# SiLU of the experts from PSUM with its limit behind it, and a new order of the input stage and of head 0

## What was changed

Experts: ScalarE takes SiLU straight from PSUM, unlimited, and the limit of the gate becomes a minimum with GATE_LIMIT = 1.702 x 7 x sigmoid(1.702 x 7) in the glu operation; the linear half gets its + 1 through a row of ones in the bias matmul, so that its limits are 8 and -6. Input stage: the parameter rows are loaded by ScalarE's queue and transposed behind the first tile of x, each tile gets its root and scale by itself, and the transposes go into eight banks (in the order XT_BANK; the last column goes into bank 1, when the parameters have left it). Head 0: the gates of heads 0 and 1 ahead of piece 0, those of heads 2 and 3 behind piece 1; the log-sigmoid, scans, differences and products of head 0 ahead of the rest; pieces 6 to 11 and their splits later; SiLU of r of head 0 as one operation after the norm's root. The two new functions gla_differences and gla_decayed hold the operations that gla_dve had in its two loops, unchanged but for their waits in head 0.

```diff
...
+GATE_LIMIT = ALPHA * LIMIT / (1.0 + math.exp(-ALPHA * LIMIT))
 CAP = 96
...
             elif kind == "v":
+                if i == 1:
+                    act.wait_ge(scan_ok, 4 + 2 * HEADS)
                 op = nc.scalar.activation(v_w[i][:, j, :], src, ACT.Copy)
...
+                    act.wait_ge(scan_ok, 4 + 4)
+                op = nc.scalar.activation(r_w[i % 2][:, j, :], src, ACT.Silu if i else ACT.Copy)
             elif kind == "z":
...
+        XT_BANK = (6, 7, 4, 5, 2, 3, 0, 1)
...
-        HEAD_PIECES = ({"start": (8, 9), "score": (), "kd": (), 0: (), 1: (10,), "end": (11,)},
+        HEAD_PIECES = ({"start": (), "score": (6,), "kd": (7,), 0: (8,), 1: (9,), "end": (10, 11)},
...
                 pe.wait_ge(st_ok, h * 6)
+            else:
+                pe.wait_ge(cum_v, 4)
             for d in range(2):
...
             pe.wait_ge(kd_ok, h * 2 + 2)
-            if h == 0:
-                pe.wait_ge(cum_v, 4)
...
             at_step = HEAD_PIECES[h]
-            gla_exps(act, h, 0)
-            gla_exps(act, h, 1)
-            if h == 0:
-                takes(act, (6, 7))
+            if h:
+                gla_exps(act, h, 0)
+                gla_exps(act, h, 1)
...
             nc.scalar.activation(stat[:, 24:28], stat[:, 20:24], ACT.Sqrt).then_inc(o_sq, 1)
+            if h == 0:
+                act.wait_ge(pc_taken, 8)
+                nc.scalar.activation(r0, r0, ACT.Silu).then_inc(gate_a, 1)
             if h < HEADS - 1:
                 takes(act, at_step["end"])
...
-        HEAD_SPLITS = ({"d0": (), "d1": (10, 11), "scan": (12, 13), "loop": (), "after": (14,), "o": (15,)},
+        HEAD_SPLITS = ({"d0": (), "d1": (6, 7), "scan": (8, 9), "loop": (10,), "after": (11, 12, 13), "o": (14, 15)},
...
+
         def gla_dve(v, h):
             splits = HEAD_SPLITS[h]
+            if h:
+                gla_differences(v, h, 0)
+                gla_differences(v, h, 1)
+                v.wait_ge(pc_taken, N_HEAD[h] + 2)
             for d in range(2):
...
                 split_low(v, n)
-            v.wait_ge(pc_taken, N_HEAD[h] + (8 if h % 2 == 0 else 4))
+            if h:
+                v.wait_ge(pc_taken, N_HEAD[h] + (8 if h % 2 == 0 else 4))
+            else:
+                v.wait_ge(gate_a, 7)
...
         def gla_scalar(act):
+            pr = par_rows
...
+            act.wait_ge(zeroed, 5)
+            nc.scalar.activation(stat[:, 63:64], stat[:, 62:63], ACT.Sqrt).then_inc(x_sq, 1)
             for t in range(NT):
                 act.wait_ge(x_in[t], 16)
-                if t:
-                    act.wait_ge(x_sq, t)
+                act.wait_ge(x_sq, 2 * t + 1)
                 nc.scalar.activation(junk, xw3[:, t, :], ACT.Square, accum_out=stat[:, t:t + 1]).then_inc(x_sq, 1)
-            act.wait_ge(x_ms, 1)
-            nc.scalar.activation(stat[:, 8:8 + NT], stat[:, 4:4 + NT], ACT.Sqrt).then_inc(x_sq, 1)
+                act.wait_ge(x_sq, 2 * t + 2)
+                nc.scalar.activation(stat[:, 8 + t:9 + t], stat[:, t:t + 1], ACT.Sqrt, scale=1.0 / D, bias=stat[:, 62:63]).then_inc(x_sq, 1)
             act.wait_ge(small_in, 48)
-            act.wait_ge(zeroed, 4)
             nc.scalar.activation(ws_high[:, :], ws_raw, ACT.Copy).then_inc(ws_hi, 1)
-            split_high(act, 0)
-            split_high(act, 1)
             act.wait_ge(par_ok, 2)
             for c in range(NK):
                 act.wait_ge(xT_ps, c + 1)
-                nc.scalar.activation(xh[:, c, :], ps[:, 2 + c % 2, :], ACT.Copy, scale=par[:, R_MIX + c:R_MIX + c + 1]).then_inc(xT_hi, 1)
-            split_high(act, 2)
+                nc.scalar.activation(xh[:, c, :], ps[:, XT_BANK[c], :], ACT.Copy, scale=par[:, R_MIX + c:R_MIX + c + 1]).then_inc(xT_hi, 1)
+            split_high(act, 0)
             act.wait_ge(small_ps, 1)
             nc.scalar.activation(lr_T[0:48, :], ps[0:48, 6, :], ACT.Copy).then_inc(small_a, 1)
             nc.scalar.activation(dt_T[64:128, :], ps[64:128, 6, :], ACT.Copy).then_inc(small_a, 1)
-            split_high(act, 3)
-            takes(act, (0,))
-            for b in range(2):
-                half = slice(b * 4 * SEQ, (b + 1) * 4 * SEQ)
-                act.wait_ge(gate_z, 4 * (b + 1))
-                nc.scalar.activation(lsB[:, half], lsA[:, half], ACT.Abs).then_inc(gate_a, 1)
-                if b == 0:
-                    takes(act, (1,))
+            split_high(act, 1)
+            split_high(act, 2)
+            act.wait_ge(gate_z, 4)
+            nc.scalar.activation(lsB[:, half(0)], lsA[:, half(0)], ACT.Abs).then_inc(gate_a, 1)
+            act.wait_ge(gate_a, 1)
+            nc.scalar.activation(lsB[:, half(0)], lsB[:, half(0)], ACT.Exp, scale=-1.0).then_inc(gate_a, 1)
             act.wait_ge(bc_in, 16 * 6)
             nc.scalar.activation(neg_a, neg_a, ACT.Exp).then_inc(dt_a, 1)
             act.wait_ge(dt_v, 2)
             nc.scalar.activation(e_, e_, ACT.Exp, scale=-1.0).then_inc(dt_a, 1)
-            for b in range(2):
-                half = slice(b * 4 * SEQ, (b + 1) * 4 * SEQ)
-                act.wait_ge(gate_a, b + 1)
-                nc.scalar.activation(lsB[:, half], lsB[:, half], ACT.Exp, scale=-1.0).then_inc(gate_a, 1)
-            takes(act, (2,))
+            split_high(act, 3)
+            takes(act, (0,))
+            act.wait_ge(gate_a, 2)
+            nc.scalar.activation(lsB[:, half(0)], lsB[:, half(0)], ACT.Ln, bias=1.0).then_inc(gate_a, 1)
             act.wait_ge(dt_v, 3)
             nc.scalar.activation(l_, u_, ACT.Ln).then_inc(dt_a, 1)
-            for b in range(2):
-                half = slice(b * 4 * SEQ, (b + 1) * 4 * SEQ)
-                act.wait_ge(gate_a, 2 + b + 1)
-                nc.scalar.activation(lsB[:, half], lsB[:, half], ACT.Ln, bias=1.0).then_inc(gate_a, 1)
-            takes(act, (3,))
+            takes(act, (1,))
+            act.wait_ge(gate_z, 8)
+            nc.scalar.activation(lsB[:, half(1)], lsA[:, half(1)], ACT.Abs).then_inc(gate_a, 1)
+            gla_exps(act, 0, 0)
+            gla_exps(act, 0, 1)
+            act.wait_ge(gate_a, 4)
+            nc.scalar.activation(lsB[:, half(1)], lsB[:, half(1)], ACT.Exp, scale=-1.0).then_inc(gate_a, 1)
+            takes(act, (2,))
+            act.wait_ge(gate_a, 5)
+            nc.scalar.activation(lsB[:, half(1)], lsB[:, half(1)], ACT.Ln, bias=1.0).then_inc(gate_a, 1)
             act.wait_ge(dt_v, 9)
             nc.scalar.activation(l_, r_, ACT.Ln).then_inc(dt_a, 1)
-            takes(act, (4, 5))
+            takes(act, (3, 4, 5))
...
+            for t in range(NT):
+                if t == 2:
+                    v.wait_ge(par_T, 2)
+                    nc.vector.tensor_copy(par[:, :], ps[:, 1, 0:N_PAR]).then_inc(par_ok, 1)
+                    nc.vector.tensor_copy(conv_par[:, :], ps[:, 1, 128:128 + (TAPS + 1) * NCT]).then_inc(par_ok, 1)
+                v.wait_ge(x_sq, 2 * t + 3)
+                nc.vector.reciprocal(stat[:, 12 + t:13 + t], stat[:, 8 + t:9 + t]).then_inc(x_ms, 1)
+                v.wait_ge(x_ms, t + 1)
                 nc.vector.tensor_scalar(xw3[:, t, :], xw3[:, t, :], stat[:, 12 + t:13 + t], None, ALU.mult).then_inc(x_sc, 1)
             v.wait_ge(ws_hi, 1)
             nc.vector.tensor_tensor(ws_low[:, :], ws_raw, ws_high[:, :].bitcast(F32), ALU.subtract).then_inc(ws_lo, 1)
             for c in range(NK):
                 v.wait_ge(xT_hi, c + 1)
-                nc.vector.scalar_tensor_tensor(xl[:, c, :], ps[:, 2 + c % 2, :], par[:, R_MIX + c:R_MIX + c + 1], xh[:, c, :].bitcast(F32),
+                nc.vector.scalar_tensor_tensor(xl[:, c, :], ps[:, XT_BANK[c], :], par[:, R_MIX + c:R_MIX + c + 1], xh[:, c, :].bitcast(F32),
                                                ALU.mult, ALU.subtract).then_inc(xT_lo, 1)
             split_low(v, 0)
...
             gate_in(0)
             gate_in(1)
-            split_low(v, 3)
-            split_low(v, 4)
-            gate_in(2)
-            gate_in(3)
+            split_low(v, 1)
+            split_low(v, 2)
             v.wait_ge(masks, 5)
-            for half in range(KG):
-                q = slice(half * CH, (half + 1) * CH)
+            for half_ in range(KG):
+                q = slice(half_ * CH, (half_ + 1) * CH)
                 for d, m in ((0, low), (1, high)):
                     nc.vector.tensor_copy(gmask[q, :].rearrange("p (d t i) -> p d t i", d=2, t=NT)[:, d],
                                           m[q, q].unsqueeze(1).broadcast_to([CH, NT, CH])).then_inc(scan_ok, 1)
             nc.vector.memset(s_m, 0.0).then_inc(pads, 1)
-            split_low(v, 5)
+            v.wait_ge(dtT_ps, 1)
+            v.wait_ge(bc_in, 16 * 6)
+            dt_raw = ps[:, 7, 0:256].rearrange("p (t h) -> p t h", t=NT)
+            nc.vector.tensor_tensor(z_, dt_raw, dtb_bc.unsqueeze(1).broadcast_to([P, NT, 64]), ALU.add).then_inc(dt_v, 1)
+            v.wait_ge(dt_v, 1)
+            nc.vector.scalar_tensor_tensor(e_, z_, -1.0, z_, ALU.mult, ALU.max).then_inc(dt_v, 1)
+
```

(201 more changed lines are left out.)

47 lines of the change are left out of this document (18 added, 29 removed).

## What the kernel has to compute

```
xn = rmsnorm(x, norm_mix_g);  q, k, v, r, lr_f, lr_b, z, xbc, dt_raw, g_gla, g_ssd = split(xn @ w_in)
log_a = log_sigmoid(lr @ fw2 + fb) / 16                     # forward and backward, 4 heads x 128
o   = gla_scan(q, k, v, log_a_f) + flip(gla_scan(flip(q), flip(k), flip(v), flip(log_a_b)))
o   = rmsnorm(o) * silu(r)                                  # heads in order, chunks of 64
y   = two-way SSD scan of silu(conv(xbc)), gated by silu(z), normed
h   = x + (sigmoid(g_gla) * (o @ w_up_gla) + sigmoid(g_ssd) * (y @ w_up_ssd)) @ w_out
h   = h + moe(rmsnorm(h))                                   # top 4 of 32 experts
expert: hdn = xblk @ w1[e] + b1[e]
        gate = min(hdn[:, :1024], 7);  lin = clip(hdn[:, 1024:], -7, 7)
        yb = (gate * sigmoid(1.702 * gate) * (lin + 1)) @ w2[e] + b2[e]
out = rmsnorm(h)
```

## Baseline

| | |
|---|---|
| three runs | 2067.83 us median, 2067.15 to 2075.22 |
| profiled execution | 2062.58 us, its span 2060.8 us |
| TensorE busy | 1971.5 us, 96% |
| VectorE busy | 1586.9 us, 77% |
| ScalarE busy | 1223.9 us, 59% |
| TensorE busy, 0 to 20 / 20 to 40 / 40 to 60 us | 5.44 / 18.61 / 15.20 us |
| TensorE busy, 60 to 80 / 80 to 100 / 100 to 120 us | 19.73 / 13.27 / 18.02 us |
| TensorE busy, 1000 to 1500 us (experts) | 496.56 us |

### Its profile

How to read it: one execution, slowest core, us unless ns; L and a number is a source line. 1 busy time by engine, 2 the same in 40 slices (tenths; PEclk the granted TensorE clock), 3 DMA queues, 4 the chain that set the end, 5 groups by cost and what they waited for, 6 DMA issues and landing times.

```text
span 2060.8 us, 25927 instructions
## 1 busy us (share of the span) xinstructions
PE 1971.5 (96%) x9234; PEld 1595.1 (77%) x9234; DVE 1586.9 (77%) x1527; ACT 1223.9 (59%) x1061; POOL 246.6 (12%) x174
## 2 busy tenths in 40 slices
PE   6889799999999999999999999999999999999998
PEld 4678677677777888768888888888888788888886
DVE  4753637878675226479989999999999999899997
ACT  4554535446344213347777777777777777777775
POOL 0000032442612000101010000001000010100000
PEclk9899999999999999889999999999999999999999
DMA  5222524442534934479999999999999999999995
GB/s 135 64 85 69 164 72 146 131 143 82 174 92 162 349 114 156 161 279 365 375 370 372 361 374 366 368 372 367 370 359 372 360 367 372 363 374 358 378 351 193
DMA packets 211717, 540.16 MB, mean 262 GB/s; under 512 B 16339, under 2 KB 131445, under 8 KB 174728
## 3 DMA queue, kind: packets, MB, share of 16 engines
q1 hardware_dynamic: 204600, 518.54, 69.3%
q0 software_dynamic: 7056, 20.80, 4.3%
HBM read 512.08 MB, written 31.20 MB: 264 GB/s over the span
## 4 chain that ended last, share of the span: by engine, by line
PE 49%; issue 9%; DVE 8%; ACT 3%; DMA 2%; SPq 1%; DVEq 0%; ACTq 0%; POOLq 0%
PE ps L1776 29%; PE ps L1840 4%; DVE w_low L1675 4%; PE ps L241 3%; PE ps L242 3%; PE ps L243 3%; ACT w_high L1669 3%; PE ps L1769 1%; DVE late_c L1795 1%; PE ps L1813 1%; DVE late_c L1788 1%; DMA residual_rows<-late_b 1%; SPq L2211 1%; DMA ssd_low<-ssd_out_T 1%; DVE temps L1225 1%
## 5 line engine op out<-in xcount | busy, mean ns | idle before, releaser
L1675 DVE TENSOR_TENSOR w_low<-ring_b,w_high 128x2048 fp32r<-128x2048 f32 x192 | 436.0, 2286 | 42.8 <-ACT w_high L1669 42.6
L1675 DVE TENSOR_TENSOR w_low<-ring_a,w_high 128x2048 fp32r<-128x2048 f32 x192 | 435.4, 2286 | 41.9 <-ACT w_high L1669 41.7
L1669 ACT ACTIVATE w_high<-ring_a 128x2048 fp32r<-128x2048 f32 x192 | 368.2, 1919 | 156.2 <-PE ps L1776 114.6
L1669 ACT ACTIVATE w_high<-ring_b 128x2048 fp32r<-128x2048 f32 x192 | 368.3, 1919 | 151.2 <-PE ps L1776 109.3
L1776 PE MATMUL ps<-w_high,rows_high 128*128 128x512 f32 x1024 | 403.1, 394 | 0.4 <-DVE w_low L1675 0.3
L1776 PE MATMUL ps<-w_high,rows_low 128*128 128x512 f32 x1024 | 400.2, 391 | 0.0
L1776 PE MATMUL ps<-w_low,rows_high 128*128 128x512 f32 x1024 | 399.4, 390 | 0.0
L1776 PEld LDWEIGHTS ps<-w_high,rows_high 128*128 128x128 f32 x1024 | 193.0, 188 | 41.9 <-DVE w_low L1675 2.4
L1776 PEld LDWEIGHTS ps<-w_high,rows_low 128*128 128x128 f32 x1024 | 192.6, 188 | 41.0
L1776 PEld LDWEIGHTS ps<-w_low,rows_high 128*128 128x128 f32 x1024 | 193.0, 189 | 40.1
L236 DVE TENSOR_TENSOR unit_low<-unit_raw,unit_high 128x1024 fp32r<-128x1024 f32 x108 | 140.8, 1315 | 90.1 <-ACT unit_high L231 89.8
(11 more groups left out here) (372 smaller groups left out, 2917.6 us busy)
## 6 DMA issues: line engine op xcount, KB each, us to landing
ring_a<-in_w SPq DMA_DIRECT2D x192, 1024.0 KB, 7.4
ring_b<-in_w SPq DMA_DIRECT2D x192, 1024.0 KB, 7.5
unit_raw<-in_w_in SPq DMA_DIRECT2D x80, 512.0 KB, 4.2
temps<-cum_rows SPq DMA_DIRECT2D x16, 1024.0 KB, 7.6
unit_raw<-in_w_up_ssd SPq DMA_DIRECT2D x16, 512.0 KB, 7.9
ssd_out_T<-y_high SPq DMA_DIRECT2D x4, 1024.0 KB, 6.4
ssd_out_T<-y_low SPq DMA_DIRECT2D x4, 1024.0 KB, 6.6
ssd_high<-ssd_out_T SPq DMA_DIRECT2D x4, 1024.0 KB, 11.2
```

The costliest lines, as they stand in the source:

```text
L1669: nc.scalar.activation(w_hi[:, split_at(it, j)], slot(at, 1)[:, 0, :], ACT.Copy).then_inc(w_hi_ok, 1)
L1675: nc.vector.tensor_tensor(w_lo[:, split_at(it, j)], slot(at, 1)[:, 0, :], w_hi[:, split_at(it, j)].bitcast(F32), ALU.subtract).then_inc(w_ ...
```

## Forecast, written ahead of the run

The prediction took TensorE as what the kernel waits for from start to end. Input stage 8, head 0 1 and experts 7 sum to 16 us off 2067.8 us, giving 2052 us, range 2043 to 2060 us.

## On the chip

The changed kernel took 2032.01 us (median of four runs, 2026.83 to 2039.81) against 2067.49 us before (2066.12 to 2075.22). The profiled execution has a span of 2027.7 us, 33.1 us less than before.

What follows compares the result with a forecast made beforehand.

Steps and rivals of the forecast that it cites:

- The experts' term: Experts: TensorE's wait of about 0.25 us for the last low half in some 30 passes goes; 7 us off.
- The input stage: Kernel start: eight banks and a root per tile start piece 0 9 us earlier, 1 us given back to gates; 8 us off.
- Head 0: Head 0: pieces 6 to 9 fill old waits, about 7 us of new TensorE idle around pieces 4 and 5; net 1 us gained.
- The other part of this term: Head 0: part of the score waits goes, as pieces 6 to 9 now fill them; no separate size given.
- The other side: Head 0: longer VectorE and ScalarE orders, more table changes and later cumulative sums add 25 us of TensorE idle, leaving 2078 us.
- The transfers: Experts: transfers have slack, as ScalarE's splits wait for TensorE and not for data; no size given.

## Afterwards

### Why the prediction was wrong: right direction and places, two of three sizes too small

**The main cause.** The change takes 36 us off (2067.5 to 2032.0 us) by two parts that add up within the noise. With the experts' part alone the kernel before took 19 us less (2050.3 against 2069.3 us), with the input stage and head 0 alone 15 us less (2054.1 us). In the experts it is VectorE's 1.2 us gate limit, which stood ahead of the last low half of w2 (the part of an expert's weights that TensorE's down matmuls wait for) in each pass: with one operation of that length put back in VectorE's order, and ScalarE's SiLU left early and from PSUM, the changed kernel was 1.0%, or 21 us, slower again. At the start it is the new input stage (eight banks, a root for each tile, the parameters later; no run parts these), which brings TensorE's thirteenth projection piece 10 to 12 us forward, and the new order of head 0, which brings 6 us more.

**The experts' term (forecast 7 us, measured 17 to 21 us) was mis-sized, and this is the main failure.** The step was that TensorE waits about 0.25 us for the last low half in each of some 30 passes, 7.4 us in all, and that this is what its removal gives. The wait, its cause and its end were right. The size was read from the matmul rows, and these are drawn 0.39 us long while matmuls start 0.227 us apart, so 0.16 us of each gap is covered by the matmul before it. The starts themselves were 0.40 us late at the stall and 0.11 us at the next matmul: 0.51 us, and with the slightly wide starts up to the end of the tile 0.58 us a pass. The weight loader's row of the kernel before says 20.1 us in 30 waits, and first to last bias matmul fell from 1116.6 to 1099.3 us (from 1120.4 us where only the start had been changed). ScalarE's SiLU took 1.00 us from PSUM and 1.06 us from SBUF, about the same, as the forecast had it. The Trainium skill (Perfetto Trace Analysis, Tensor Engine Instruction) says that a matmul's end in a profile is estimated, not observed; the trace agrees, since rows of one engine overlap by 0.16 us.

**The input stage (forecast 8 us, measured 8 us at piece 1 and 10 to 12 us at piece 12) was right in its mechanism and near in size.** Eight banks leave VectorE's low copies to pace it; the last ended at 20.2 us, forecast near 20 us. Piece 0 of the projection started at 24.3 us, forecast near 23 us (32.5 us before), and piece 1 8.4 us earlier than before. One argument in it was turned round: 1 us was taken off because the gates of heads 0 and 1 now stand ahead of piece 0. But they are work that is done by then, so they give nothing back; with the gates behind it piece 0 started at 20.7 us.

**Head 0 (forecast 1 us net, measured 6 us by the start of piece 12 and 8 us by the medians) was mis-sized.** The step was the 7 us of new TensorE idle around pieces 4 and 5, because VectorE has fourteen products and two scans ahead of the copies of the cumulative sums. Only 1.8 us came at piece 4 and 1.0 us at piece 6. VectorE was through its products at 60.8 us and copied the sums at 62.96 us, while piece 4 ran from 60.59 to 67.9 us: the long order ended under a piece that was running anyway. With the old head order put back in the changed kernel, piece 12 started at 124.5 us instead of 118.7 us, and the wait of 6.7 us for the copy of piece 6 was back. The wait for the splits of the V pieces, which was to stay at 4.8 us, was 2.6 us with the new order and 4.8 us with the old one. The wait of 6.7 us had also been priced too low: behind it TensorE's granted clock was 0.50 for 2.7 us, and the piece took 6.9 us and not 5.4 us. The other part of this term failed as well: the score matmuls' waits, part of which were to go, did not shrink (10.4 us before, 10.7 us after).

**The other side did not come.** More table changes and longer orders in head 0 might have added 25 us; no wait of more than 1.8 us is new there.

**The transfers did not stop the gain, as forecast.** The DMA engines' share does not show it, as it is 1.00 before and 1.01 after. What shows it is that ScalarE waited for no transfer ahead of a high half from 900 to 2000 us, before or after, only for TensorE, and that the experts drew 374 GB/s against 369 GB/s.

### What to carry to other kernels

Price a TensorE stall by the starts of the matmuls around it or by the weight loader's waits, not by the matmuls' idle time: here 7.4 us of matmul idle was 17 to 21 us of time, and a kernel with 499.2 of 500 us "busy" got through fewer matmuls in that stretch (2326) than one with 496.6 us (2333). Look also at the granted clock behind a long wait: 6.7 us of waiting cost 8.2 us. Where one engine prepares operands in a fixed order for another, look for the operation ahead of the last one that is needed in time; 1.2 us there cost (1116.6 - 1099.3) / 31 = 0.56 us in each pass, and moving an operation of that length behind took only 8 us off where removing one took 19 us, as another wait, of the up matmuls, came in its place.

### What the runs showed that was not expected

A scatter issued by GpSimd took 2.00 us instead of 1.44 us when only VectorE's order had been moved. In one pass of that trace the issue ran from 1429.40 to 1431.40 us and began under a low half of VectorE (1427.80 to 1430.08 us); in the kernel before it ran from 1425.80 to 1427.24 us and began when the low half had just ended. It is so in every pass: all 29 scatters of that trace began under a low half and ended 1.31 to 1.36 us behind its end, also the one that began 1.2 us ahead of that end and took 2.54 us. The kernel before shows the same at its gathers. Eight of the 29 began 0.08 to 0.19 us behind the start of a low half; they took 2.91 to 3.01 us, and each ended 0.80 to 0.82 us behind the low half's end. The other 21 took 0.92 to 1.06 us.

The Trainium skill (SBUF — State Buffer, SBUF: two separate sides) describes a port pair that VectorE and GpSimd share, which an operation holds for its whole length. These traces agree, since the issue's end follows the low half's end and not its own start. No run took VectorE's work away from the scatter, so that the port is what holds it is argued and not shown.
